# Weight sums and low parts on GpSimd, and weights split two tiles ahead, in the feed-forward stages of a two-layer encoder step

### What does this kernel compute?

```python
    xn = rmsnorm(x, g_ffn)
    x = x + (jax.nn.silu(xn @ w_gate) * (xn @ w_up)) @ w_down     # w_gate, w_up: 1024 x 2816, w_down: 2816 x 1024
```

### What was edited?

GpSimd, which had no part in the feed-forward, now makes the weight sums of the pairs and the low parts `b_lo` of the token operands, walking the same list of steps; the sign of one sum and of the token operand T3 that meets it is turned. `mixed_halves` is cut in two steps: `b_norm` scales the token blocks of one index, `b_sum` makes their sums, T1 and T3 in one instruction; the steps are spread over the half tiles. In the plain tiles the split of a weight is placed two tiles ahead of its use, its high part behind the first half of a tile and its low part behind the second, where it was one tile ahead. At the start of a run of pairs the splits of the second weight and of the sums are placed later. The load that overwrites a gate weight of a pair waits for GpSimd's sums too.

```diff
+++ after.py
@@ -279,7 +279,11 @@
 
         q = prepared(run[0])
         at = max(i for i, step in enumerate(steps) if step[0] == "unit" and step[1][0:2] == (first["na"] - 1, 0))
-        steps[at:at] = q["sum"] + q["a"] + q["c"] + q["lo_c"] + q["b"] + ([] if first["fresh"] else q["d"])
+        first_c = q["c"] + q["lo_c"]
+        if first["fresh"]:
+            steps[at + 1:at + 1] = first_c
+        steps[at:at] = q["sum"] + q["a"] + ([] if first["fresh"] else first_c)
+        steps.extend(q["b"] + ([] if first["fresh"] else q["d"]))
         for p in run:
             q = prepared(p + 1)
             steps.append(("s_pair", p))
@@ -296,16 +300,22 @@
         steps.extend([("s_hid", run[-1]), ("s_hid_hi", run[-1]), ("s_hid_lo", run[-1])])
 
     g0 = tile("gate", 0)
-    steps.extend([g0[0], *ahead(), ("norm_sum", 2), g0[1], ("norm", 2), g0[2]])
-    spread = [("b_x", 0), ("b_x", 1), ("b_lo", 0), ("b_x", 2), ("b_lo", 1), ("b_x", 3), ("b_lo", 2), ("b_lo", 3)]
+    steps.extend([g0[0], *ahead(), ("norm_sum", 2), g0[1], ("norm", 2), g0[2], ("b_norm", 0)])
+    spread = [[step] for k in range(1, KH) for step in (("b_sum", k - 1), ("b_norm", k))] + [[("b_sum", KH - 1)]]
     for f in range(N_FF):
         ms = range(f * HID, min(FT, (f + 1) * HID))
-        for kind, m in [(kind, m) for m in ms if m < PLAIN_FF for kind in ("gate", "up")][f == 0:]:
-            for part in tile(kind, m):
-                steps.append(part)
-                if spread:
-                    what, k = spread.pop(0)
-                    steps.extend([(what, k), ("b_hi", k)] if what == "b_x" else [(what, k)])
+        plain = [(kind, m) for m in ms if m < PLAIN_FF for kind in ("gate", "up")][f == 0:]
+        for left, (kind, m) in zip(range(len(plain) - 1, -1, -1), plain):
+            two = tile(kind, m)
+            n = len(units) - 1
+            early.add(n)
+            ahead_of = n + 2 if left > 1 else None
+            for part in range(2):
+                steps.append(two[part])
+                if ahead_of:
+                    steps.append((("hi", "lo")[part], ahead_of))
+                for step in spread.pop(0) if spread else []:
+                    steps.extend([step] + ([("b_hi", step[1]), ("b_lo", step[1])] if step[0] == "b_sum" else []))
         pair_run([m for m in ms if m >= PLAIN_FF])
         residual(DOWN[f])
...
                 self.v_stored = [s("v_stored0"), s("v_stored1")]
@@ -698,6 +709,8 @@
                         if n < len(units):
                             if n >= RAW:
                                 sp.wait_ge(split_lo, n - RAW + 1)
+                                if units[n - RAW]["w"] == "w_gate" and "pair" in units[n - RAW]:
+                                    sp.wait_ge(sums_in, 4 * units[n - RAW]["pair"] + 4)
                             load(raw[:, n % RAW], dram["weights"][n].rearrange("p (k c) -> p k c", c=P), raw_in[n % RAW])
 
                     def to(name):
@@ -1207,7 +1220,7 @@
                             if role == "a":
                                 act.wait_ge(raw_in[n % RAW], 16 * (n // RAW + 1))
                             else:
-                                act.wait_ge(sums_in, 3 * p + 1)
+                                act.wait_ge(sums_in, 4 * p + 4)
                             if i >= 2:
                                 act.wait_ge(unit_done, pairs[p - 2]["n" + role] + 1)
                             elif i == 0:
@@ -1216,7 +1229,7 @@
                                 act.wait_ge(unit_done, q["na0"])
                             af(hi, raw[:, n % RAW], ACT.Copy).then_inc(split_hi, 1)
                             return
-                        act.wait_ge(sums_in, 3 * p + (2 if role == "c" else 3))
+                        act.wait_ge(sums_in, 4 * p + (2 if role == "c" else 3))
                         if i >= 2:
                             act.wait_ge(products, 5 * (p - 2) + (3 if role == "c" else 5))
                         else:
@@ -1539,23 +1552,6 @@
                         dve.wait_ge(S.hid_hi_s, j + 1)
                         v.tensor_tensor(hid_lo[:, j % HID, :], hid[:], hid_hi[:, j % HID, :].bitcast(F32), ALU.subtract).then_inc(S.hid_lo_s, 1)
 
-                    def sum_weights(p):
-
-                        q = pairs[p]
-                        for n in (q["na"], q["nb"]):
-                            dve.wait_ge(raw_in[n % RAW], 16 * (n // RAW + 1))
-                        if p:
-                            dve.wait_ge(sums_lo, 2 * p)
-                        ra, rb = raw[:, q["na"] % RAW], raw[:, q["nb"] % RAW]
-                        s1, s2, s4 = (w_sum[:, n] for n in range(3))
-                        own[0] += 1
-                        v.tensor_tensor(s1, rb[:, 0:KH], rb[:, KH:KT], ALU.add).then_inc(own_dve, 1)
-                        v.tensor_tensor(rb[:, 0:KH], ra[:, 0:KH], rb[:, 0:KH], ALU.subtract).then_inc(sums_in, 1)
-                        dve.wait_ge(own_dve, own[0])
-                        v.tensor_tensor(s2, s1, ra[:, 0:KH], ALU.subtract).then_inc(sums_in, 1)
-                        dve.wait_ge(sums_in, 3 * p + 2)
-                        v.tensor_tensor(s4, ra[:, KH:KT], s2, ALU.subtract).then_inc(sums_in, 1)
-
                     def split_pair(p, role):
 
                         q = pairs[p]
@@ -1569,21 +1565,22 @@
                             src, done = w_sum[:, 0:2].rearrange("p s k c -> p (s k) c") if role == "c" else w_sum[:, 2], sums_lo
                         v.tensor_tensor(lo, src, hi.bitcast(F32), ALU.subtract).then_inc(done, 1)
 
-                    def mixed_halves(k):
+                    def normed_halves(k):
 
                         x = b_new[k % 2]
                         if k >= 2:
                             dve.wait_ge(S.b_lo_s, k - 1)
                         r = rstd[:].rearrange("p (h t) -> p h t", h=2)
                         for k_x, o in ((k, x[:, B11::B12 - B11, :]), (k + KH, x[:, B21:B22 + 1, :])):
-                            last = v.scalar_tensor_tensor(out=o, in0=xT[:, k_x, :].rearrange("p (h t) -> p h t", h=2),
-                                                          scalar=par[:, l, 16 + k_x:17 + k_x], in1=r, op0=ALU.mult, op1=ALU.mult)
-                        settle(last)
-                        t1 = v.tensor_tensor(x[:, T1, :], x[:, B12, :], x[:, B11, :], ALU.subtract)
-                        own[0] += 1
-                        t1.then_inc(own_dve, 1)
-                        v.tensor_tensor(x[:, T3, :], x[:, B22, :], x[:, B12, :], ALU.subtract)
-                        dve.wait_ge(own_dve, own[0])
+                            v.scalar_tensor_tensor(out=o, in0=xT[:, k_x, :].rearrange("p (h t) -> p h t", h=2),
+                                                   scalar=par[:, l, 16 + k_x:17 + k_x], in1=r, op0=ALU.mult, op1=ALU.mult).then_inc(S.b_normed, 1)
+
+                    def mixed_halves(k):
+
+                        x = b_new[k % 2]
+                        dve.wait_ge(S.b_normed, 2 * k + 2)
+                        settle(v.tensor_tensor(x[:, T1:T3 + 1:T3 - T1, :], x[:, B12:B12 + 1, :].broadcast_to([P, 2, HALF]),
+                                               x[:, B11:B22 + 1:B22 - B11, :], ALU.subtract))
                         settle(v.tensor_tensor(x[:, T2, :], x[:, B22, :], x[:, T1, :], ALU.subtract))
                         v.tensor_tensor(x[:, T4, :], x[:, B21, :], x[:, T2, :], ALU.subtract).then_inc(S.b_in, 1)
 
@@ -1614,16 +1611,10 @@
                             evacuate(j)
                         elif kind == "lo":
                             split(j)
-                        elif kind == "b_x":
+                        elif kind == "b_norm":
+                            normed_halves(j)
+                        elif kind == "b_sum":
                             mixed_halves(j)
-                        elif kind == "b_lo":
-                            if j == 0:
-                                tile_full(dve, l, "co", KT - 1)
-                            dve.wait_ge(S.b_hi_s, j + 1)
-                            dve.wait_ge(S.b_in, j + 1)
-                            v.tensor_tensor(b_lo[:, :, j, :], b_new[j % 2][:, 0:7, :], b_hi[:, :, j, :].bitcast(F32), ALU.subtract).then_inc(S.b_lo_s, 1)
-                        elif kind == "s_sum":
-                            sum_weights(j)
                         elif kind == "s_lo":
                             split_pair(*j)
                         elif kind == "s_c11":
@@ -1911,6 +1902,34 @@
                                                 own_chunk, ALU.mult).then_inc(S.diag_done, 1)
                     pool.wait_ge(S.diag_done, 7)
 
+                    def sum_weights(p):
+
+                        q = pairs[p]
+                        for n in (q["na"], q["nb"]):
+                            pool.wait_ge(raw_in[n % RAW], 16 * (n // RAW + 1))
+                        if p:
+                            pool.wait_ge(sums_lo, 2 * p)
+                        ra, rb = raw[:, q["na"] % RAW], raw[:, q["nb"] % RAW]
```

(21 more changed lines are left out.)

### What did one profiled run look like?

How to read it: one execution, slowest core, us unless ns; L and a number is a source line. 1 busy time by engine, 2 the same in 40 slices (tenths; PEclk the granted TensorE clock), 3 DMA queues, 4 the chain that set the end, 5 groups by cost and what they waited for, 6 DMA issues and landing times.

```text
span 1798.1 us, 33606 instructions
## 1 busy us (share of the span) xinstructions
PE 1729.0 (96%) x13928; PEld 1654.9 (92%) x13928; DVE 1115.4 (62%) x2348; ACT 706.0 (39%) x1234; POOL 21.6 (1%) x22
## 2 busy tenths in 40 slices
PE   7999999999988999999999999999999799999996
PEld 7899889998888999999999988899879799999996
DVE  5675776545467658658566666845445684684764
ACT  4311444424343425425342224533334443452442
POOL 0100000000000000000011000000000000000000
PEclk9999999999999999999999999999999899999998
DMA  5322234324122323333342122342322132333332
GB/s 198 94 66 75 66 96 141 89 76 128 57 70 72 105 85 104 95 94 96 114 143 66 60 87 85 94 130 89 100 94 71 52 101 91 96 98 94 95 104 75
DMA packets 52638, 168.37 MB, mean 94 GB/s; under 512 B 6920, under 2 KB 9992, under 8 KB 51976
## 3 DMA queue, kind: packets, MB, share of 16 engines
q1 hardware_dynamic: 52488, 166.23, 30.2%
HBM read 155.02 MB, written 11.15 MB: 92 GB/s over the span
## 4 chain that ended last, share of the span: by engine, by line
PE 82%; DVE 10%; ACT 4%; issue 3%; DMA 0%; SPq 0%; DVEq 0%; ACTq 0%
PE proj L918 16%; PE proj L920 16%; PE proj L921 16%; PE proj L856 7%; PE proj L858 7%; PE proj L857 7%; PE work L1114 2%; PE work L1130 2%; PE work L1101 1%; DVE w_lo L1436 1%; PE proj L908 1%; ACT w_hi L1174 1%; PE work L961 1%; PE proj L909 1%; PE proj L910 1%
## 5 line engine op out<-in xcount | busy, mean ns | idle before, releaser
L920 PE MATMUL proj<-xn_lo,w_hi 128*128 128x272 f32 x1376 | 373.3, 290 | 0.0
L921 PE MATMUL proj<-xn_hi,w_hi 128*128 128x272 f32 x1376 | 372.6, 290 | 0.0
L918 PE MATMUL proj<-xn_hi,w_lo 128*128 128x272 f32 x1376 | 295.9, 297 | 14.3 <-DVE w_lo L1412 9.4
L1436 DVE TENSOR_TENSOR w_lo<-raw,w_hi 128x1024 fp32r<-128x1024 f32 (+1 forms) x197 | 236.6, 1203 | 54.5 <-ACT w_hi L1174 53.3
L920 PEld LDWEIGHTS proj<-xn_lo,w_hi 128*128 128x128 f32 x1376 | 261.6, 190 | 0.0
L921 PEld LDWEIGHTS proj<-xn_hi,w_hi 128*128 128x128 f32 x1376 | 261.1, 190 | 0.0
L1174 ACT ACTIVATE w_hi<-raw 128x1024 fp32r<-128x1024 f32 (+1 forms) x197 | 202.0, 1032 | 134.8 <-PE proj L921 133.3
L918 PEld LDWEIGHTS proj<-xn_hi,w_lo 128*128 128x128 f32 x1376 | 217.1, 191 | 19.9 <-DVE w_lo L1412 9.4
L1523 DVE TENSOR_TENSOR xT<-xT,proj 128x272 f32<-128x272 f32 x160 | 62.7, 434 | 227.4 <-PE proj L921 227.4
L920 PE MATMUL proj<-hid_lo,w_hi 128*128 128x272 f32 x704 | 189.5, 288 | 0.0
L921 PE MATMUL proj<-hid_hi,w_hi 128*128 128x272 f32 x704 | 189.2, 288 | 0.0
(11 more groups left out here) (329 smaller groups left out, 3461.6 us busy)
## 6 DMA issues: line engine op xcount, KB each, us to landing
raw<-in_weights SPq DMA_DIRECT2D x270, 512.0 KB, 3.6
out_k_fm<-kh SPq DMA_DIRECT2D x8, 272.0 KB, 2.2
out_y_fm<-y SPq DMA_DIRECT2D x8, 272.0 KB, 2.4
m_in<-in_mem SPq DMA_DIRECT2D x2, 1024.0 KB, 7.9
bias<-in_bias SPq DMA_DIRECT2D x2, 1024.0 KB, 6.9
out_p_att_v<-vtok_a SPq DMA_DIRECT2D x8, 256.0 KB, 2.0
out_mk_fm<-mkT SPq DMA_DIRECT2D x8, 256.0 KB, 4.2
xkT<-in_mem_kT SPq DMA_DIRECT2D x8, 256.0 KB, 3.2
```

What stands on the lines that cost most here:

```text
L918: mm(pb[h][:, 0:HALF], wl, xh[:, a:b], start=first, stop=False)
L920: mm(pb[h][:, 0:HALF], wh, xl[:, a:b], start=False, stop=False)
L921: last = mm(pb[h][:, 0:HALF], wh, xh[:, a:b], start=False, stop=final)
L1436: v.tensor_tensor(w_lo[:, s, 0:nt, :], raw[:, r, 0:nt, :], w_hi[:, s, 0:nt, :].bitcast(F32), ALU.subtract).then_inc(split_lo, 1)
```

### How fast was the old version?

| | before |
|---|---|
| time, median of three runs (lowest to highest) | 1800.87 us (1799.43 to 1801.94) |
| the profiled execution: its own time, its span | 1799.9 us, 1798.1 us |
| TensorE busy | 1729.0 us, 96% of the span |
| VectorE busy | 1115.4 us, 62% |
| ScalarE busy | 706.0 us, 39% |
| GpSimd busy | 21.6 us, 1%, 22 instructions |
| chain of waits that ended last, by engine | TensorE 82%, VectorE 10%, ScalarE 4%, issue 3% |
| mean granted TensorE clock | 0.986 |

### Faster or slower?

New time over old: 1.0151, so slower.

The change made the kernel slower: 1828.3 us (median of four executions, 1826.28 to 1829.09) against 1800.9 us, a ratio of 1.0151 with a 95% interval of [1.0133, 1.0169]. The profiled execution has a span of 1827.3 us, 29.2 us longer than the one before. In its chain of waits that ended last GpSimd now has 12% and TensorE 63%, where TensorE had 82%.

The account below looks back on a forecast made before the run. TensorE was taken to bound nearly the whole span (96% busy). Of 28.2 us lost in the entries, 2 x 6 us stay, so 16 us gained from 1800.9 us: 1785 us, range 1772 to 1801.

Parts of the forecast that it names:

- The bound: Entries of the two feed-forward stages: TensorE loses 17.6 + 10.6 = 28.2 us there, and the change cannot gain more.
- The sum: Entries: 28.2 us less one remaining wait of perhaps 6 us in each of two layers, 16 us gained.
- The pairs: Pair stage: nothing gained, since TensorE has no gaps; sums and splits have slack of most of a pair.
- The other side: Pairs: engines excluding each other at shared memory ports need 1.6 us too much a pair, 1831 us; slower had 0.17.

### Why was the prediction wrong?

The forecast was 1785 us, a gain of 16 us; the kernel took 1828.3 us, 27 us more than before. The main cause of the slowdown is the weight sums on GpSimd, which every pair needs (a pair is a gate and an up tile multiplied together, 84 matmuls): with them alone back on VectorE the kernel took 1791.8 us. They turned a stage in which TensorE hardly waited, 0.7 us in all 36 pairs, into one paced by a loop of waits through GpSimd, ScalarE and VectorE, at 11.85 us for a steady pair against 10.4 us of matmuls. Between marks in the two traces, the entries (the plain tiles at the start of a layer's feed-forward) gained 7.0 us, and the rest, with the pairs, lost 35.8 us.

- **The bound: 28.2 us is lost in the entries, and the change cannot gain more.** Right as a bound and nearly reached by the schedule alone: with every GpSimd part back on VectorE, and the splits and half steps of the change kept (the low parts `b_lo` of the token operands one step later), the kernel took 1775.1 us, 25.3 us less than before.
- **The sum: one wait of perhaps 6 us is left in each layer's entry, so 16 us are gained.** This term failed in size: 7.0 us were gained. The price of `b_lo` on GpSimd was right (forecast 4.3 us, measured 4.2 to 4.7), but not what it does to others: a VectorE subtraction of 0.73 us that fell into it took 4.43 us, and two scalings of 1.47 us took 5.55. VectorE was held for the length of GpSimd's operation, the low part of a weight for which TensorE waited stood behind it, TensorE still waited 10.5 us in the first entry, and the granted clock there was 0.87. With `b_lo` on VectorE too, and a step later, the kernel took 1775.1 us in place of the 1791.8 us with the sums alone there.
- **The pairs: "nothing is gained, since TensorE has no gaps there", and the sums "have slack of most of a pair".** This is the step that failed. No gap before does not mean no loss after: the pair stages were put at nothing and lost 35.8 us. The slack was judged for one pair by itself. GpSimd may only begin the next sums when VectorE has used the last one; VectorE does this behind the products of the hidden values, these wait for Silu, and Silu stands on ScalarE behind the split that waits for GpSimd's last sum. With Silu ahead of that split, and nothing else changed, the kernel took 1795.8 us.
- **The other side: if the engines exclude each other at shared memory ports, 1831 us.** The exclusion is real, but that the time is close is luck: its sum has 28 us gained in the entries and 58 lost in the pairs, where 7.0 and 35.8 were measured. It took 12.0 us a pair as the least that the two engines need, and counted VectorE's operations that read PSUM among those that exclude; with Silu first, the same operations on the same engines went through in 10.85 us a pair. After the change neither engine was full: VectorE's busy time in 20 us of the pair stage fell from 17.70 to 12.05 us, and it idled 2.48 us a pair waiting for Silu. The exclusion acted through the loop: the four sums take 5.6 us where VectorE's splits read their second operand from PSUM, and 7.5 us where they read it from SBUF, and with the former the kernel took 1792.1 us. Longer operations and the order of steps were both needed; taking either away brought the time back. The Trainium skill, "SBUF — State Buffer", section "SBUF: two separate sides", says that a GpSimd operation that reads SBUF and a VectorE operation with two SBUF inputs exclude each other for a whole instruction; 4.43 for 0.73 us, and the free run with a PSUM operand, agree.
- **What the account by the loop itself missed.** Making the low part of d, the third sum of a pair, ahead of that of b, its second weight, should have taken 1.15 us a pair from the loop; it took 0.3 us, and the kernel needed 1823.3 us. The subtraction moved beside the sums and they took 8.0 us, and a second loop, of the sums and the load that waits for the last of them, stood at 11.55 us. Releasing that load earlier as well left 1822.4 us, since the sums then lasted 8.3 us and the first loop stood at the same 11.55 us. So here a loop's length could not be forecast by striking an operation out, since that operation and those that stay in the loop hold each other up.

Open is how far the pairs fall with both loops cut at once and the sums on GpSimd: not tried.

### What carries over to other kernels?

Before work is moved to an idle engine, follow what it produces around to the step that lets it begin again, through the order of every queue on the way: the sum of that loop, not the busy share of any engine, is to be held against the time of the bounding engine. GpSimd was not free beside VectorE here: one of its operations of 4.26 us, with two SBUF operands, made a VectorE operation with two SBUF operands 3.7 us longer when they met. Try the new order of steps without the move first; here the order, with `b_lo` a step later, was worth 25 us (1775.1 us), and moving the sums and `b_lo` to GpSimd gave that back and more (1828.3 us, 53 us longer).

### What was not expected of the hardware?

VectorE operations with one PSUM operand ran at full pace beside GpSimd's operations (1.22 us for 128 x 1024 beside a sum), while those with two SBUF operands were held for up to 4.1 us (two scalings of 1.47 us took 5.55). Undisturbed, GpSimd takes 1.28 us for 128 x 512 in float32 and 4.2 us for 128 x 1904, against 0.68 and 2.13 us on VectorE. The Trainium skill, "GPSIMD Engine Reference", section "4.1 Engine selection", puts two-input operations there at about twice VectorE's time; the ratios of 1.9 and 2.0 agree.
